# Feed-forward part: low halves of the weights by VectorE, eight and six weight buffers, the product one block behind

## The chip, the cores and the metric
One Trainium2 chip, 8 NeuronCores, each with TensorE (PE), VectorE (DVE), ScalarE (ACT), GpSimd (POOL) and SyncE (SP, which issues the DMAs here). All eight cores run the same program on their own share of the frames. The metric is the device time in microseconds of the slowest core. Nothing is exchanged between cores.

## The reference
One layer of a streaming encoder, for 2048 new frames of a prompt and 32 of a sample stream, width 1024, all in float32:
```
z = RMSNorm(x) @ W_in               -> conv group A, attention group B, S5 group C
x = x + mixed @ w_out               mixed = group-wise RMSNorm(A | B | C)
h = RMSNorm(x)
x = x + (silu(dwconv3(h @ w_gate)) * (h @ w_up)) @ w_down        width 2816
```
dwconv3 is a causal depthwise convolution with 3 taps and a bias. Its last two input rows are returned as state (new_ffn_conv), and the states of the other groups are returned too. The change concerns the last two lines.

## The kernel before
Each core computes 256 frames of the prompt and 4 of the sample, with 2 frames before each, 264 columns in all (MIX; FW = 262 without the first two). Activations lie transposed: 128 channels on the partitions, frames along the free dimension.

A float32 product is made from three fp32r passes (three_passes, L217 to L219): the stationary weights and the moving activations are each split in a high half, which is an fp32r copy, and a low half, what the copy leaves. Activations are split once. Weights are split as they come in, in units. A unit is 8 blocks of 128x128 (128x1024, 512 KB): 12 units for W_in, 8 for w_out (numbers 12 to 19), 44 for w_gate and w_up in turn (20 to 63; U_GU is 20), and 24 for w_down (64 to 87; U_DN is 64), three for each of the 8 output tiles with 8, 8 and 6 blocks. Unit n passes through these hands:
- SP: load(n), a DMA into raw[n % 4], waits until PE has used unit n-4 (s_used).
- ScalarE: hi(n), L693, raw to w_hi[n % 3], waits for the landing and until PE has used unit n-3.
- VectorE (L1005) or GpSimd (L553): lo(n), raw minus w_hi into w_lo, which has the same memory as raw. low_on_vector(n) says who: VectorE if n % 3 is 1 (or 4 <= n < 12), else GpSimd.
- PE waits for the low half of the unit (lowered(n)), makes 24 matmuls of it, 8 blocks by 3 passes, and adds 1 to s_used.

Each engine runs its instructions in the order in which they are written; waits are on semaphores by hand. So a hi or lo stands in its engine's queue at a place chosen in the code, three units ahead of PE (HI).

The out projection (units 12 to 19) makes one output tile a unit. VectorE adds it to the residual (L1445), scales it (x_gain, L1449), ScalarE squares it (L962) and makes its high half xf_hi (L954), VectorE its low half xf_lo (L1434). ScalarE's hi(U_OUT + o + 3) stands ahead of the square of tile o. Then PE sums the squares behind unit 21, ScalarE takes the root and VectorE the reciprocal r2 (L1456).

The gate/up stage runs over 22 blocks f of 128 of the 2816 channels, two units each (gate 20+2f, up 21+2f), with two sets of PSUM banks and of f_gate, f_a and f_u. VectorE in a block: f_gate = gate times r2 (L1461), left, the last two columns of both streams kept as state (L1463, 4 columns), the halo, the first two columns of both streams set from the past (L1467, 4 columns), a lo if it is its own, taps 1 and 0 into f_a (L1470, L1472), f_u = up times r2 (L1476), f_u = f_a times f_u (L1479), a lo if its own, h_lo (L1482). ScalarE: a hi, f_a = last tap and bias (L979, behind the halo), silu (L984, behind the taps), a hi, h_hi (L988, behind the product). PE takes the gate unit of block f when f_gate(f-2) has been read.

The down part has 8 output tiles of 66 matmuls over h_hi and h_lo; VectorE adds each to the residual (L1487), SP stores it. SP issues loads 16 to 87 in one loop after the stores of the states.

Of the kernel before, what the change touches and what calls it, by code (L numbers as in the profile page):

```python
# [17 lines left out]
F32 = mybir.dt.float32  # L18
# [6 lines left out]
P = 128  # L25
# [70 lines left out]
RAW, HI = 4, 3  # L96

# [4 lines left out]
def low_on_vector(n):  # L102

    return n % 3 == 1 or 4 <= n < NZ
# [129 lines left out]
def encoder_step(nc, w, out):  # L234
# [90 lines left out]

    uT = [A.sb(f"u_t{i}", [P, S_N]) for i in range(2)]
# [20 lines left out]
    jp = [a.sb(f"tile_power{i}", [P, PAIRS, PT]) for i in range(2)]  # L347
    v_at = A.sb("v_at", [P, LOC // CHUNK, P])
# [13 lines left out]
    h0 = [A.sb(f"h0_{i}", [P, PAIRS]) for i in range(2)]  # L362

# [38 lines left out]
    s_raw = [sem(f"w_in{i}") for i in range(RAW)]  # L402
# [29 lines left out]
    def unit(n):  # L432
        return s_raw[n % RAW], 16 * (n // RAW + 1)
# [16 lines left out]
    def _(sp):  # L450
        def load(n):
            if n >= RAW:

                sp.wait_ge(s_used, n - RAW + 1)
            c = unit_blocks(n) * P
            if n < U_OUT:
                src = w["w_z"][n]
            elif n < U_GU:
                src = w["w_o"][n - U_OUT]
            elif n < U_DN:  # L460
                src = w["w_gu"][n - U_GU]
# [3 lines left out]
            sp.dma_start(raw[n % RAW][:, 0:c], src).then_inc(s_raw[n % RAW], 16)  # L465
# [68 lines left out]
        for n in range(NZ + RAW, UNITS):  # L534
            load(n)
# [954 lines left out]
    def _(pe):  # L1490
        def z(u):
# [248 lines left out]
        for o, i0, i1 in [(0, 0, half), (1, 0, half), (0, half, KD), (1, half, KD)] + [(o, 0, KD) for o in range(2, KD)]:  # L1740
# [4 lines left out]
            for i in range(i0, i1):  # L1745
# [4 lines left out]
                ins = three_passes(pe, out_b[o % 2][:, 0:MIX], w_hi[n % HI][:, c], w_lo[n % RAW][:, c], xm_hi[:, k, :], xm_lo[:, k, :], i == 0, i == KD - 1)  # L1750
            if i1 == KD:
                ins.then_inc(s_used, 1)
        for f in range(NF):
            for s, (b, at, w_, done) in enumerate(((gate_b[f % 2], 0, MIX, s_fgate), (up_b[f % 2], BACK, FW, s_fup))):
# [4 lines left out]
                for k in range(KD):  # L1759
# [3 lines left out]
                    ins = three_passes(pe, b[:, 0:w_], w_hi[n % HI][:, c], w_lo[n % RAW][:, c], xf_hi[:, k, at:MIX], xf_lo[:, k, at:MIX], k == 0, k == KD - 1)  # L1763
# [5 lines left out]
        for o in range(KD):  # L1769
            if o >= 2:  # L1770
                pe.wait_ge(s_yadd, o - 1)
            for g in range(len(FG)):
                n = U_DN + len(FG) * o + g
                pe.wait_ge(*lowered(n))
                for i in range(FG[g]):
# [4 lines left out]
                    ins = three_passes(pe, down_b[o % 2][:, 0:FW], w_hi[n % HI][:, c], w_lo[n % RAW][:, c], h_hi[:, f, :], h_lo[:, f, :], f == 0, f == NF - 1)  # L1780
# [139 lines left out]
```

## Time and profile before
| | us |
|---|---|
| median of 2 runs | 572.47 (567.37 and 577.57) |
| the profiled execution | 568.86 |
| its span, slowest core (core 3) | 567.1 |
| spans of the 8 cores | 560.5 to 567.1 |

The span is from the first to the last instruction of a core; the time of the execution has 1.8 us around it. Rows are of core 3. Times are in us from the start of the span unless marked ns; "idle before" is time in which the engine did nothing ahead of the instruction, with what ended it. The granted clock of PE is 1.00 at 2.4 GHz and 0.50 at 1.2 GHz.

### The profile page before, as it was taken

Reading aid. Unit: us, or ns where it says so; the run is one execution under the profiler, and the core shown is the slowest. Engines: PE = TensorE matmul, PEld = TensorE weight load, DVE = VectorE, ACT = ScalarE, POOL = GpSimd, SP = SyncE. Lnnn points to the kernel's source line nnn. Section 1 sums busy time; section 2 is a strip of 40 time slices with the busy share of each in tenths; the row PEclk is TensorE's granted clock in tenths of the full one; section 3 lists DMA queues with packets and bytes.
Section 4 is the critical chain, followed back from the end, with each engine's and each line's share of the span. In section 5 each row is a group of like instructions: output and inputs, shape, how many; then the busy total and the mean of one; then the engine's idle time right before and its main releaser. Section 6 shows DMA issues by size and latency. Waiting matters only on the chain.

```text
span 567.1 us, 7645 instructions; the slowest of 8 cores (560.5 to 567.1 us)
## 1 busy us (share of the span) xinstructions
PE 452.4 (80%) x2930; PEld 404.3 (71%) x2930; DVE 412.5 (73%) x610; ACT 248.3 (44%) x441; POOL 266.6 (47%) x165
## 2 busy tenths in 40 slices
PE   0759667996975894758969878977977977999998
PEld 0657667985874653424569878977977977989997
DVE  3987999798899899995135876788787887852211
ACT  5657464742314252324473535434444444434241
POOL 3899812296439264490001353353553444363552
PEclk9979878997878686955857989999999999899999
DMA  8824830322112300000001534444444444456554
GB/s 213 260 55 114 281 90 1 114 74 70 57 61 75 132 2 0 2 0 0 3 0 44 179 113 150 132 133 143 150 149 149 139 137 149 125 141 175 172 178 131
DMA packets 20476, 60.85 MB, mean 107 GB/s; under 512 B 3240, under 2 KB 6088, under 8 KB 20312
## 3 DMA queue, kind: packets, MB, share of 16 engines
q1 hardware_dynamic: 20440, 60.36, 34.6%
q8 instruction: 23, 0.38, 0.3%
q14 instruction: 13, 0.11, 0.1%
HBM read 58.42 MB, written 1.98 MB: 107 GB/s over the span
## 4 chain that ended last, share of the span: by engine, by line
DVE 47%; PE 28%; ACT 10%; issue 7%; DMA 6%; POOL 1%; SPq 0%; ACTq 0%; DVEq 0%
PE bank L217 6%; PE bank L218 6%; PE bank L219 6%; DVE h_lo L1482 6%; DVE left L1463 5%; DVE w_lo L1005 5%; DVE sig L1041 4%; ACT w_hi L693 4%; DVE pre_ss L1085 3%; DVE pre_lo L1088 2%; DVE s_v L1279 2%; DVE s_t L997 2%; PE bank L1663 2%; DVE f_a L1470 2%; DVE f_a L1472 2%
## 5 line engine op out<-in xcount | busy, mean ns | idle before, releaser
L553 POOL TENSOR_TENSOR w_lo<-w_raw,w_hi 128x1024 fp32r<-128x1024 f32 (+1 forms) x54 | 129.5, 2406 | 222.7 <-ACT w_hi L693 222.6
L217 PE MATMUL bank<-xf_hi,w_hi 128*128 128x264 f32 (+1 forms) x352 | 105.6, 300 | 24.6 <-POOL w_lo L553 15.5
L693 ACT ACTIVATE w_hi<-w_raw 128x1024 fp32r<-128x1024 f32 (+1 forms) x88 | 90.6, 1031 | 53.8 <-DMA w_raw<-in_w_dn 32.5
L218 PE MATMUL bank<-xf_lo,w_hi 128*128 128x264 f32 (+1 forms) x352 | 103.7, 295 | 0.0
L219 PE MATMUL bank<-xf_hi,w_lo 128*128 128x264 f32 (+1 forms) x352 | 103.1, 293 | 0.0
L217 PEld LDWEIGHTS bank<-xf_hi,w_hi 128*128 128x128 f32 x352 | 69.8, 198 | 28.4 <-POOL w_lo L553 17.3
L218 PEld LDWEIGHTS bank<-xf_lo,w_hi 128*128 128x128 f32 x352 | 69.9, 199 | 0.0
L219 PEld LDWEIGHTS bank<-xf_hi,w_lo 128*128 128x128 f32 x352 | 69.9, 199 | 0.0
L217 PE MATMUL bank<-w_c_hi,pre_hi 128*128 128x256 f32 x112 | 38.6, 345 | 38.0 <-DVE pre_lo L1088 20.4
L1005 DVE TENSOR_TENSOR w_lo<-w_raw,w_hi 128x1024 fp32r<-128x1024 f32 x34 | 45.1, 1327 | 31.8 <-ACT w_hi L693 31.8
L217 PEld LDWEIGHTS bank<-w_c_hi,pre_hi 128*128 128x128 f32 x112 | 26.4, 236 | 39.7 <-issue 39.7
L217 PE MATMUL bank<-h_hi,w_hi 128*128 128x262 f32 x176 | 50.6, 287 | 3.1 <-POOL w_lo L553 2.5
L218 PE MATMUL bank<-h_lo,w_hi 128*128 128x262 f32 x176 | 50.2, 285 | 0.0
L219 PE MATMUL bank<-h_hi,w_lo 128*128 128x262 f32 x176 | 50.0, 284 | 0.0
L217 PE MATMUL bank<-x_hi,w_hi 128*128 128x320 f32 (+3 forms) x96 | 36.4, 379 | 14.9 <-issue 14.9
L1482 DVE TENSOR_TENSOR h_lo<-f_u,h_hi 128x262 fp32r<-128x262 f32 x22 | 34.3, 1561 | 10.6 <-ACT h_hi L988 10.6
L979 ACT ACTIVATE f_a<-f_gate,small 128x262 f32<-128x262 f32 x22 | 13.4, 608 | 59.6 <-DVE f_gate L1467 59.6
L627 POOL TENSOR_TENSOR s_t<-s_v,turn 128x1184 f32<-128x1184 f32 x4 | 14.7, 3674 | 51.6 <-ACT s_v L698 28.8
L218 PE MATMUL bank<-w_c_lo,pre_hi 128*128 128x256 f32 x112 | 36.4, 325 | 0.0
L219 PE MATMUL bank<-w_c_hi,pre_lo 128*128 128x256 f32 x112 | 36.3, 324 | 0.0
L217 PEld LDWEIGHTS bank<-h_hi,w_hi 128*128 128x128 f32 x176 | 33.2, 189 | 4.0 <-POOL w_lo L553 3.3
L1041 DVE SCALAR_TENSOR_TENSOR sig<-a,small,sig 128x320 f32<-128x320 f32 x29 | 35.1, 1210 | 0.8
(284 smaller groups left out, 1160.3 us busy)
## 6 DMA issues: line engine op xcount, KB each, us to landing
w_raw<-in_w_gu SPq DMA_DIRECT2D x44, 512.0 KB, 3.5
w_raw<-in_w_dn SPq DMA_DIRECT2D x16, 512.0 KB, 3.9
pre_raw<-in_x_pre SPq DMA_DIRECT2D x14, 512.0 KB, 7.1
w_raw<-in_w_z SPq DMA_DIRECT2D x12, 512.0 KB, 4.1
w_raw<-in_w_o SPq DMA_DIRECT2D x8, 512.0 KB, 3.6
w_raw<-in_w_dn SPq DMA_DIRECT2D x8, 384.0 KB, 3.2
x_own<-in_x_own SPq DMA_DIRECT2D x4, 480.0 KB, 12.2
x_res<-in_x_res SPq DMA_DIRECT2D x1, 1056.0 KB, 7.5
```

What stands on the lines that cost most here:

```text
L217: pe.matmul(out, s_hi, m_hi, start=first, stop=False)
L218: pe.matmul(out, s_hi, m_lo, start=False, stop=False)
L219: return pe.matmul(out, s_lo, m_hi, start=False, stop=last)
L553: pool.tensor_tensor(w_lo[n % RAW][:, 0:c], raw[n % RAW][:, 0:c], w_hi[n % HI][:, 0:c].bitcast(F32), ALU.subtract).then_inc(s_lo_pool, 1)
L627: pool.tensor_tensor(tt[2][:], vv[1][:], e[0], ALU.mult)
L693: act.activation(w_hi[n % HI][:, 0:c], raw[n % RAW][:, 0:c], ACT.Copy).then_inc(s_hi, 1)
L979: act.activation(x[:], fg[f % 2][:, BACK:MIX], ACT.Identity, scale=S["ftaps"][:, TAPS * f + 2:TAPS * f + 3], bias=S["fbias"][:, f:f + 1]). ...
L1005: dve.tensor_tensor(w_lo[n % RAW][:, 0:c], raw[n % RAW][:, 0:c], w_hi[n % HI][:, 0:c].bitcast(F32), ALU.subtract).then_inc(s_lo_dve, 1)
L1041: dve.scalar_tensor_tensor(out=acc[:], in0=av[t][:, k:k + CONV_N], scalar=c, in1=acc[:], op0=ALU.mult, op1=ALU.add).then_inc(s_conv, 1)
L1085: dve.tensor_reduce(pss[j % 2][:], pre_sq[:].rearrange("p k f -> p f k"), AX.X, ALU.add).then_inc(s_padd, 1)
L1463: dve.tensor_copy(left[:, f, :].rearrange("p (a b) -> p a b", b=BACK), spaced(g, MIX_P - BACK, MIX_S)).then_inc(s_kept, 1)
L1482: dve.tensor_tensor(h_lo[:, f, :], fu[f % 2][:], h_hi[:, f, :].bitcast(F32), ALU.subtract).then_inc(s_hlo, 1)
```

## The change
DEEP_FROM is unit 20, LEAD is 4. From unit 20 on raw has 8 buffers and w_hi 6. The new ones lie where buffers of the attention and S5 parts were, so SP waits for ten stores and the last low half of the mixed tiles before load 24. From unit 24 on every low half is VectorE's; GpSimd's last one is lo(23). hi and lo stand four units ahead of PE. left moves to ScalarE. The product of block f-1 stands behind the halo of block f, h_hi(f-1) behind f_a(f), h_lo(f-1) behind f_u(f). The slot tables (raw_slot, hi_slot) start again at unit 20, and the waits follow from the unit that used a slot last (slot_before). Elsewhere `n % HI` and `n % RAW` became hi_slot(n) and raw_slot(n).
```diff
+DEEP_FROM, DEEP_RAW, DEEP_HI = U_GU, 8, 6
+LEAD = 4
...
-    return n % 3 == 1 or 4 <= n < NZ
+    return n % 3 == 1 or 4 <= n < NZ or n >= U_GU + LEAD
+def raw_slot(n):
+    return n % RAW if n < DEEP_FROM else (n - DEEP_FROM) % DEEP_RAW
+def hi_slot(n):
+    return n % HI if n < DEEP_FROM else (n - DEEP_FROM) % DEEP_HI
+def slot_before(slot_of, n):
+    return max((m for m in range(n) if slot_of(m) == slot_of(n)), default=None)
...
+    a = Arena(nc, ut_at, v_at_from)
+    more_raw, more_lo = twins(a, "w_raw_more", "w_lo_more", DEEP_RAW - RAW, [P, KD * P])
+    raw, w_lo = raw + more_raw, w_lo + more_lo
+    w_hi = w_hi + [a.sb(f"w_hi_more{i}", [P, KD * P], F32R) for i in range(DEEP_HI - HI)]
...
-        return s_raw[n % RAW], 16 * (n // RAW + 1)
+        return s_raw[raw_slot(n)], 16 * sum(raw_slot(m) == raw_slot(n) for m in range(n + 1))
...
-            if n >= RAW:
-                sp.wait_ge(s_used, n - RAW + 1)
+            before = slot_before(raw_slot, n)
+            if before is not None:
+                sp.wait_ge(s_used, before + 1)
...
-        for n in range(NZ + RAW, UNITS):
+        for n in range(NZ + RAW, DEEP_FROM + RAW):
+            load(n)
+        sp.wait_ge(s_stored, 16 * (STORES - 1 - KD))
+        sp.wait_ge(s_mlo, KD)
+        for n in range(DEEP_FROM + RAW, UNITS):
...
-            if n >= HI:
-                act.wait_ge(s_used, n - HI + 1)
+            before = slot_before(hi_slot, n)
+            if before is not None:
+                act.wait_ge(s_used, before + 1)
...
-            act.activation(w_hi[n % HI][:, 0:c], raw[n % RAW][:, 0:c], ACT.Copy).then_inc(s_hi, 1)
+            act.activation(w_hi[hi_slot(n)][:, 0:c], raw[raw_slot(n)][:, 0:c], ACT.Copy).then_inc(s_hi, 1)
...
             new_hi(o)
-        for n in range(U_OUT + KD - 1 + HI, U_GU + 1 + HI):
+        for n in range(U_OUT + KD - 1 + HI, U_GU + LEAD):
             hi(n)
...
         act.activation(r2[:], norm_b[:, 0:MIX], ACT.Sqrt, bias=S["eps"]).then_inc(s_r2, 1)
+        def h_hi_out(f):
+            act.wait_ge(s_fmul, f + 1)
+            act.activation(h_hi[:, f, :], fu[f % 2][:], ACT.Copy).then_inc(s_hhi, 1)
         for f in range(NF):
-            n = U_GU + 2 * f
-            x = fa[f % 2]
-            if f == 0:
-                hi(n + 1 + HI)
-            elif f > 1:
-                hi(n + HI)
+            n, g, x = U_GU + LEAD + 2 * f, fg[f % 2], fa[f % 2]
+            act.wait_ge(s_fgate, f + 1)
+            act.activation(left[:, f, :].rearrange("p (a b) -> p a b", b=BACK), spaced(g, MIX_P - BACK, MIX_S), ACT.Copy).then_inc(s_kept, 1)
             act.wait_ge(s_halo, f + 1)
...
                 act.wait_ge(s_fmul, f - 1)
-            act.activation(x[:], fg[f % 2][:, BACK:MIX], ACT.Identity, scale=S["ftaps"][:, TAPS * f + 2:TAPS * f + 3],
+            act.activation(x[:], g[:, BACK:MIX], ACT.Identity, scale=S["ftaps"][:, TAPS * f + 2:TAPS * f + 3],
                            bias=S["fbias"][:, f:f + 1]).then_inc(s_c1, 1)
-            if f < 2:
-                hi(n + 2 - f + HI)
+            if f:
+                h_hi_out(f - 1)
+            hi(n)
             act.wait_ge(s_fconv, f + 1)
             act.activation(x[:], x[:], ACT.Silu).then_inc(s_fsilu, 1)
-            if f > 1:
-                hi(n + 1 + HI)
-            act.wait_ge(s_fmul, f + 1)
-            act.activation(h_hi[:, f, :], fu[f % 2][:], ACT.Copy).then_inc(s_hhi, 1)
-        for n in range(U_DN + HI, UNITS):
+            hi(n + 1)
+        h_hi_out(NF - 1)
+        for n in range(U_DN + LEAD, UNITS):
             hi(n)
...
         chain.link(dve.reciprocal(r2[:], r2[:]))
+        def gate_times_up(f):
+            dve.wait_ge(s_fup, f + 1)
+            dve.wait_ge(s_fsilu, f + 1)
+            dve.tensor_tensor(fu[f % 2][:], fa[f % 2][:], fu[f % 2][:], ALU.mult).then_inc(s_fmul, 1)
+        def h_rest(f):
+            dve.wait_ge(s_hhi, f + 1)
+            dve.tensor_tensor(h_lo[:, f, :], fu[f % 2][:], h_hi[:, f, :].bitcast(F32), ALU.subtract).then_inc(s_hlo, 1)
         for f in range(NF):
...
             dve.wait_ge(s_used, n + 1)
+            if f >= 2:
+                dve.wait_ge(s_kept, 1 + f - 1)
             dve.tensor_tensor(g[:], gate_b[f % 2][:, 0:MIX], r2[:], ALU.mult).then_inc(s_fgate, 1)
             dve.wait_ge(s_fgate, f + 1)
-            dve.tensor_copy(left[:, f, :].rearrange("p (a b) -> p a b", b=BACK), spaced(g, MIX_P - BACK, MIX_S)).then_inc(s_kept, 1)
...
             dve.scalar_tensor_tensor(out=edge, in0=edge, scalar=S["later"], in1=past, op0=ALU.mult, op1=ALU.add).then_inc(s_halo, 1)
-            lo(n + HI)
+            if f:
+                gate_times_up(f - 1)
+            lo(n + LEAD)
             dve.wait_ge(s_c1, f + 1)
...
             dve.tensor_tensor(fu[f % 2][:], up_b[f % 2][:, 0:FW], r2[:, BACK:MIX], ALU.mult).then_inc(s_fup, 1)
-            dve.wait_ge(s_fup, f + 1)
-            dve.wait_ge(s_fsilu, f + 1)
-            dve.tensor_tensor(fu[f % 2][:], x[:], fu[f % 2][:], ALU.mult).then_inc(s_fmul, 1)
-            lo(n + 1 + HI)
-            dve.wait_ge(s_hhi, f + 1)
-            dve.tensor_tensor(h_lo[:, f, :], fu[f % 2][:], h_hi[:, f, :].bitcast(F32), ALU.subtract).then_inc(s_hlo, 1)
+            if f:
+                h_rest(f - 1)
+            lo(n + 1 + LEAD)
+        gate_times_up(NF - 1)
+        h_rest(NF - 1)
         for o in range(KD):
             for n in range(len(FG)):
-                lo(U_DN + len(FG) * o + n + HI)
+                lo(U_DN + len(FG) * o + n + LEAD)
             dve.wait_ge(s_used, U_DN + len(FG) * (o + 1))
```

## Rows read from the trace of the kernel before

**Rows 1.** The page: busy time by engine; the chain that ended last, by engine.
```profile
PE 452.4 (80%) x2930; PEld 404.3 (71%) x2930; DVE 412.5 (73%) x610; ACT 248.3 (44%) x441; POOL 266.6 (47%) x165
...
DVE 47%; PE 28%; ACT 10%; issue 7%; DMA 6%; POOL 1%; SPq 0%; ACTq 0%; DVEq 0%
```

**Rows 2.** Windows: gate/up stage (columns PE, PEld, DVE, ACT, POOL; PEclk, DMA share, GB/s).
```profile
343.69:496.35 152.66, 130.50 (x990) 126.94 (x989) 122.73 (x183) 68.92 (x105) 65.50 (x28) 0.96 0.44 142
```

**Rows 3.** Waits between 344 and 502 us (total, times, longest).
```profile
POOL w_lo L553 <- ACT w_hi L693: 93.1, 23, 7.3
...
PE bank L217 <- POOL w_lo L553: 15.5, 9, 2.2
```

**Rows 4.** Groups by form, 344 to 502 us: two VectorE lines.
```profile
L1482 DVE TENSOR_TENSOR h_lo<-f_u,h_hi 128x262 fp32r<-128x262 f32 x21 | 32.5, 1548 | 10.1 <-ACT h_hi L988 10.1
L1463 DVE COPY left<-f_gate 128x4 f32<-128x4 f32 x22 | 27.2, 1236 | 0.8
```

**Rows 5.** Timeline at 445 us: GpSimd and VectorE.
```profile
444.58 2.58 POOL L553 TENSOR_TENSOR w_lo<-w_raw,w_hi 128x1024 fp32r<-128x1024 f32 x1
444.83 0.42 DVE L1461 TENSOR_TENSOR f_gate<-bank,x_rstd 128x264 f32<-128x264 f32 x1
...
445.28 1.90 DVE L1463 COPY left<-f_gate 128x4 f32<-128x4 f32 x1
```

**Rows 6.** Timeline, one block without GpSimd: VectorE and ScalarE, interleaved by start.
```profile
438.45 0.22 DVE L1467 SCALAR_TENSOR_TENSOR f_gate<-f_gate,small 128x4 f32<-128x4 f32 x1
...
438.59 1.22 DVE L1005 TENSOR_TENSOR w_lo<-w_raw,w_hi 128x1024 fp32r<-128x1024 f32 x1
...
438.70 0.61 ACT L979 ACTIVATE f_a<-f_gate,small 128x262 f32<-128x262 f32 x1 [2.16 <-DVE f_gate L1467]
...
439.72 0.48 DVE L1470 SCALAR_TENSOR_TENSOR f_a<-f_gate,small,f_a 128x262 f32<-128x262 f32 x1
...
440.24 0.49 DVE L1472 SCALAR_TENSOR_TENSOR f_a<-f_gate,small,f_a 128x262 f32<-128x262 f32 x1
...
440.77 0.42 ACT L984 ACTIVATE f_a<-f_a 128x262 f32<-128x262 f32 x1 [1.46 <-DVE f_a L1472]
...
441.10 1.04 ACT L693 ACTIVATE w_hi<-w_raw 128x1024 fp32r<-128x1024 f32 x1
```

**Rows 7.** Timeline of VectorE: first and last f_gate, four sums of the down part.
```profile
343.69 0.43 DVE L1461 TENSOR_TENSOR f_gate<-bank,x_rstd 128x264 f32<-128x264 f32 x1
...
496.35 0.43 DVE L1461 TENSOR_TENSOR f_gate<-bank,x_rstd 128x264 f32<-128x264 f32 x1
...
506.16 0.43 DVE L1487 TENSOR_TENSOR x_res<-x_res,bank 128x262 f32<-128x262 f32 x1 [1.12 <-PE bank L219]
...
531.76 0.43 DVE L1487 TENSOR_TENSOR x_res<-x_res,bank 128x262 f32<-128x262 f32 x1 [2.60 <-PE bank L219]
...
556.04 0.43 DVE L1487 TENSOR_TENSOR x_res<-x_res,bank 128x262 f32<-128x262 f32 x1 [2.04 <-PE bank L219]
...
564.45 0.43 DVE L1487 TENSOR_TENSOR x_res<-x_res,bank 128x262 f32<-128x262 f32 x1 [7.98 <-PE bank L219]
```

**Rows 8.** Timeline of ScalarE in block 1.
```profile
350.88 0.61 ACT L979 ACTIVATE f_a<-f_gate,small 128x262 f32<-128x262 f32 x1 [1.17 <-DVE f_gate L1467]
351.39 1.04 ACT L693 ACTIVATE w_hi<-w_raw 128x1024 fp32r<-128x1024 f32 x1
```

**Rows 9.** Timeline, end of the out projection: four engines.
```profile
323.74 0.36 PE L217 MATMUL bank<-xm_hi,w_hi 128*128 128x264 f32 x1 [0.87 <-DVE x_res L1445]
...
324.35 1.05 ACT L693 ACTIVATE w_hi<-w_raw 128x1024 fp32r<-128x1024 f32 x1
...
330.27 2.39 POOL L553 TENSOR_TENSOR w_lo<-w_raw,w_hi 128x1024 fp32r<-128x1024 f32 x1 [1.64 <-ACT w_hi L693]
...
330.43 2.38 DVE L1449 TENSOR_SCALAR x_gain<-x_res,small 128x264 f32<-128x264 f32 x1
...
333.30 0.43 DVE L1434 TENSOR_TENSOR xf_lo<-x_gain,xf_hi 128x264 fp32r<-128x264 f32 x1 [0.49 <-ACT xf_hi L954]
```

More of the change, by code:

```diff
@@ L324, in encoder_step @@
     xm_hi, xm_lo = (a.sb(f"xm_{n}", [P, KD, MIX], F32R) for n in ("hi", "lo"))
+    ut_at = A.at
     uT = [A.sb(f"u_t{i}", [P, S_N]) for i in range(2)]
@@ L347, in encoder_step @@
     jp = [a.sb(f"tile_power{i}", [P, PAIRS, PT]) for i in range(2)]
+    v_at_from = A.at
     v_at = A.sb("v_at", [P, LOC // CHUNK, P])
@@ L401, in encoder_step @@
     s_wglu, s_xres, s_bias_in, s_relw, s_mask_in = sem("w_glu_in"), sem("x_res_in"), sem("bias_in"), sem("rel_out"), sem("mask_in")
-    s_raw = [sem(f"w_in{i}") for i in range(RAW)]
+    s_raw = [sem(f"w_in{i}") for i in range(DEEP_RAW)]
     s_hi, s_lo_pool, s_lo_dve, s_used = sem("w_hi"), sem("w_lo_pool"), sem("w_lo_dve"), sem("w_used")
@@ L464, in load @@
                 src = w["w_dn"][o, :, sum(FG[:g]) * P:sum(FG[:g]) * P + c]
-            sp.dma_start(raw[n % RAW][:, 0:c], src).then_inc(s_raw[n % RAW], 16)
+            sp.dma_start(raw[raw_slot(n)][:, 0:c], src).then_inc(s_raw[raw_slot(n)], 16)
         def load_pre(j):
@@ L552, in lo @@
             pool.wait_ge(s_hi, n + 1)
-            pool.tensor_tensor(w_lo[n % RAW][:, 0:c], raw[n % RAW][:, 0:c], w_hi[n % HI][:, 0:c].bitcast(F32), ALU.subtract).then_inc(s_lo_pool, 1)
+            pool.tensor_tensor(w_lo[raw_slot(n)][:, 0:c], raw[raw_slot(n)][:, 0:c], w_hi[hi_slot(n)][:, 0:c].bitcast(F32), ALU.subtract).then_inc(s_lo_pool, 1)
         def op(o, x, y, how):
@@ L1004, in lo @@
             dve.wait_ge(s_hi, n + 1)
-            dve.tensor_tensor(w_lo[n % RAW][:, 0:c], raw[n % RAW][:, 0:c], w_hi[n % HI][:, 0:c].bitcast(F32), ALU.subtract).then_inc(s_lo_dve, 1)
+            dve.tensor_tensor(w_lo[raw_slot(n)][:, 0:c], raw[raw_slot(n)][:, 0:c], w_hi[hi_slot(n)][:, 0:c].bitcast(F32), ALU.subtract).then_inc(s_lo_dve, 1)
         def wc_gain(i):
@@ L1497, in z @@
                 c = slice(k * P, (k + 1) * P)
-                ins = three_passes(pe, b[:, 0:n], w_hi[u % HI][:, c], w_lo[u % RAW][:, c], x_hi[:, k, at:at + n], x_lo[:, k, at:at + n],
+                ins = three_passes(pe, b[:, 0:n], w_hi[hi_slot(u)][:, c], w_lo[raw_slot(u)][:, c], x_hi[:, k, at:at + n], x_lo[:, k, at:at + n],
                                    k == 0, k == KD - 1)
@@ L1749, in _ @@
                 c = slice(k * P, (k + 1) * P)
-                ins = three_passes(pe, out_b[o % 2][:, 0:MIX], w_hi[n % HI][:, c], w_lo[n % RAW][:, c], xm_hi[:, k, :], xm_lo[:, k, :], i == 0, i == KD - 1)
+                ins = three_passes(pe, out_b[o % 2][:, 0:MIX], w_hi[hi_slot(n)][:, c], w_lo[raw_slot(n)][:, c], xm_hi[:, k, :], xm_lo[:, k, :], i == 0, i == KD - 1)
             if i1 == KD:
@@ L1762, in _ @@
                     c = slice(k * P, (k + 1) * P)
-                    ins = three_passes(pe, b[:, 0:w_], w_hi[n % HI][:, c], w_lo[n % RAW][:, c], xf_hi[:, k, at:MIX], xf_lo[:, k, at:MIX], k == 0, k == KD - 1)
+                    ins = three_passes(pe, b[:, 0:w_], w_hi[hi_slot(n)][:, c], w_lo[raw_slot(n)][:, c], xf_hi[:, k, at:MIX], xf_lo[:, k, at:MIX], k == 0, k == KD - 1)
                 ins.then_inc(s_used, 1)
@@ L1779, in _ @@
                     c = slice(i * P, (i + 1) * P)
-                    ins = three_passes(pe, down_b[o % 2][:, 0:FW], w_hi[n % HI][:, c], w_lo[n % RAW][:, c], h_hi[:, f, :], h_lo[:, f, :], f == 0, f == NF - 1)
+                    ins = three_passes(pe, down_b[o % 2][:, 0:FW], w_hi[hi_slot(n)][:, c], w_lo[raw_slot(n)][:, c], h_hi[:, f, :], h_lo[:, f, :], f == 0, f == NF - 1)
                 ins.then_inc(s_used, 1)
```

## The prediction

> **What bounds the kernel now.** I read the page's shares first, then windows by stage, then the waits of the gate/up stage, then its instructions one by one. The page shows no full engine: PE 80%, VectorE 73%, GpSimd 47%, and a last chain that is nearly half VectorE [rows 1]. The 21 intervals between the first and the last f_gate of the feed-forward part take 152.66 us, 7.27 us a block, with VectorE busy 122.73 us and TensorE idle for 22 us at a mean granted clock of 0.96 of the upper level, 2.4 GHz [rows 2]. The reader is to see there that VectorE looks like the bound. The waits say what TensorE lacks: it stands 15.5 us before L217 for GpSimd's low halves, while GpSimd itself stands 93.1 us for ScalarE's high halves [rows 3]. So GpSimd is short of input, and ScalarE is late because it stands in its own queue.
>
> Where VectorE's time goes: h_lo of 262 columns takes 1.55 us on average and the 4-column copy into left 1.24 us [rows 4]. Their own lengths are far less. At 445.28 the copy takes 1.90 us and ends with GpSimd's w_lo (444.58 + 2.58 = 447.16), while f_gate, which reads PSUM, takes 0.42 inside the same GpSimd instruction [rows 5]. Without GpSimd beside them, 4-column and 262-column instructions take 0.22 and 0.49 [rows 6]. The VectorE instructions that read their operands from SBUF are held until GpSimd is through. The change takes GpSimd out, so h_lo gives back about 1.1 us a block and left leaves VectorE altogether, against 29 low halves that come to it in the gate/up stage.
>
> **The change: VectorE's own work.** One low half costs VectorE 1.13 us (438.59 to 439.72, [rows 6]). A block then holds two of them (2.26), f_gate 0.45, the halo 0.14, two taps (0.52 each), and three instructions of 262 columns at some 0.42: 5.2 us. TensorE needs 66 matmuls per 8.09 us in the down part, where it hardly waits (531.76 to 556.04 is three outputs, 24.28 us, [rows 7]), so 0.1226 us a matmul and 5.88 us for the 48 of a block. By busy shares the block would fall to 5.9 us. The order of the two queues says otherwise.
>
> **The loop between VectorE and ScalarE.** In the new order VectorE's first lo of block f (unit 24+2f) waits for hi(24+2f), which ScalarE issues in the same block behind left, f_a and h_hi(f-1); f_a waits for the halo of this block. VectorE's second lo (25+2f) waits for hi(25+2f), which ScalarE issues behind silu(f), and silu waits for the second tap, which stands behind the first lo. The next f_gate stands behind the second lo. That is a closed ring; neither 8 raw nor 6 high buffers open it, since no wait in it is for a buffer. Its length, from start to start:
> f_gate to halo 0.45 (444.83 to the next dependent start 445.28, [rows 5]); halo to f_a 0.25 (438.45 to 438.70); f_a to the next ScalarE instruction 0.51 (350.88 to 351.39, [rows 8]); h_hi(f-1) 0.33, taken from silu, which has the same 262 columns (440.77 to 441.10); hi to its lo 1.08 (1.04 and a hand-over of 0.04, the 0.25 of halo to f_a less the 0.21 that the halo takes); lo to tap 1.13; tap to tap 0.52; tap to silu 0.53; silu to hi 0.33; hi to lo 1.08; lo to f_gate 1.13; all terms without a group of their own are from [rows 6]. Sum 7.34 us.
> Beside the ring and hidden by it: the product of block f-1 starts 0.14 behind the halo, at 0.59, and is through at 1.02; h_hi comes up at 1.21, so 0.19 of cover is left, and a later product would lengthen the ring one for one. f_u and h_lo(f-1) run from about 4.7 to 5.5, and the second lo comes at 6.2. Left on ScalarE starts at 0.46 and f_a could not start before 0.70. The nearest ScalarE row is silu with a slot of 0.33, which would give 0.79, so left costs 0 to 0.09 us a block; I take 0, because a 4-column instruction moves 1/65 of silu's columns.
> The Trainium skill ("ScalarE: Activation LUTs", What ACT_TABLE_LOAD costs) gives an immediate ACTIVATE 186 ns + 0.833 ns a column, and 93 ns of overlap back to back: an estimated 0.10 us slot for 4 columns, which would end at 0.56. By it left costs nothing.
> TensorE: unit 24+2f can start at 3.8 of block f (2.62 + 1.2) and is needed for f_gate(f+2) at 14.7, so it stands idle some 1.4 us a block but isn't on the ring. It loses nothing by that unless its clock falls (below).
>
> **Block 0.** It has no h_hi(f-1) in it: 7.34 - 0.33 = 7.01. A ScalarE table load for Silu falls between hi(24) and silu, where VectorE works for over 2 us. Then 20 blocks of 7.34 = 146.8. Together 153.8 against 152.66: +1.15 us.
>
> **Ahead of it.** The slot tables change at the seam. hi(20) now waits for the end of unit 18 and hi(21) for unit 19 (before, units 17 and 18), because buffers 0 and 1 of three were last used by those. ScalarE has them in its queue ahead of the squares and high halves of x, and behind them stand xf_lo and the PE's first gate unit. Unit 18 starts at 323.74 and ends about 2.94 later, 326.7, with its result about 326.9; hi(20) was at 324.35 [rows 9]. So it moves 2.55 us later, GpSimd's lo(20) moves to 328.0 to 330.4 and holds xf_lo(5) instead of x_gain(5); hi(21) moves to 329.9 and GpSimd's lo(21) from 330.27 to 331.0, and x_gain(6), which was held for 2.38 us then, is held until it ends again, so xf_lo(6) comes at about 334.1 instead of 333.30: +0.8 us. Bounds: 0 if the stalls fall between instructions, +2.55 if the whole delay comes through. hi(23) loses its wait, which gains nothing, as the sum of squares comes later. SP's new waits (ten stores, the last mixed low half) concern work that ended before 310 us, and loads 24 to 27 go out behind load 23, where they have over 10 us; mean DMA share here is 0.44 [rows 2]. I cost the queue at 0. If that cover were gone, one load is late by at most a block.
>
> **Down part.** x_res(0) comes 9.81 us after the last f_gate (496.35 to 506.16) and x_res(7) at 564.45, 58.29 us for seven outputs of which undisturbed ones take 8.09 [rows 7]: 56.6, so 1.65 us is waiting for GpSimd's low halves. VectorE makes them in time (three times 1.13 per 8.09), so this goes: -1.65 (0 if it is DMA that remains). First output: in block 21 the first unit has 768 columns, so hi and lo are some 0.25 shorter each and the ring ends at 6.86; there stand product (+0.47 to h_hi), h_hi (+0.45 to h_lo) and h_lo (0.43), done at 8.2; the last 3 matmuls 0.37 and 0.28 for the result: 8.85 instead of 9.81, -0.95. Here the one-block delay is paid once, openly.
>
> **Sum.** +0.8 + 1.15 - 0.95 - 1.65 = -0.65 us, span 566.4. The profiled execution took 568.86 us (1.8 around its span of 567.1), so 568.2 us for the same conditions. That is 0.7% under the median of the two runs shown (572.47), which lie 1.8% apart; I forecast no change.
>
> **Rivals.**
> (1) The ring doesn't bind, TensorE does. The block is then 5.88: 20 x (7.34 - 5.88) = 29 us less, 539 us. For it: busy shares, 1.07 us of stall per block in left alone going away. Against it: the order in the code leaves no way for hi(24+2f) to come before f_a(f). It needs ScalarE to be ahead by a block. The Trainium skill ("Perfetto Trace Analysis", Identifying the Most-Contended Engine) would have the engine of highest occupancy eased first, and reads a gap that repeats as a possible lack of buffers; both point to 539, as the change eases VectorE and doubles buffers. Chance 8%; another 3% for a ring shorter by over 0.5 us.
> (2) Slower: TensorE's clock falls in the gate/up stage. TensorE now idles twice a block, and before it ran there at 0.96 [rows 2], so 8% of the time at the lower level (1.2 GHz). A block costs TensorE 5.88 + 5.88 s, s being the share of its work at the lower level, and it passes 7.34 from s = 0.25 on. At s = 0.5 it is 8.8: 20 x 1.5 = +29 us, 597; at s = 0.35 +12, 580. Against it: the same idle share as before, cut in shorter pieces. Chance 7%.
> (3) VectorE's instructions are still held although GpSimd is out (the change doesn't do what it says of contention): the product at 1.5 us would push h_hi by 0.9, and h_lo at 1.55 would start at 5.1 and end 0.4 behind the second hi: 1.3 a block, +26 us, 594. Against it: unheld rows next to held ones in the same blocks. Chance 4%.
> (4) The ring as computed: 78%. Its own range is 20 x (-0.1 to +0.15), head 0 to 2.55, down part 0 to -1.65: 565 to 573.
>
> **Numbers.** 568.2 us. Two per cent, about what a measurement here can tell from no change, is 11 us. Faster by more than that is (1): 0.11; slower (2) and (3): 0.11; within 0.78. The range takes the likeliest case with the spread of the two runs shown above it and a little of both sides: 561 to 576.
>
> **What would show it.** Right: f_gate to f_gate 7.3 to 7.4 in every block, without the old pattern of unequal blocks; VectorE idle before w_lo for ScalarE's w_hi twice a block, some 1.6 us and 0.7; h_lo near 0.43; GpSimd idle after lo(23); PE's waits all on VectorE's w_lo; first f_gate about 1 us later; x_res in the down part every 8.1 with no gap. Wrong: a block under 7.0 (then something in the ring overlaps), a clock under 0.8 in the stage, or w_hi waiting for DMA there.

## The result, and the profile after

The changed kernel takes 572.34 us (median of 11 runs, 570.95 to 574.85), the kernel before 567.0 (10 runs); the ratio is 1.0104, 95% interval 1.0085 to 1.0122. So it is slower by 1%, 5.9 us by the ratio, where I had forecast 0.65 us less. The profiled execution spans 570.8 us on core 4. In some executions, of the experiments above all, the cores of one die are granted a lower clock and take longer; a ratio is of executions without that, and where a kernel had too few of them I give the medians of all its executions.

The page after, busy time by engine and VectorE's and GpSimd's slices ([rows 1] answer to the first):

```profile
PE 455.4 (80%) x2930; PEld 402.2 (70%) x2930; DVE 406.5 (71%) x631; ACT 251.7 (44%) x463; POOL 165.5 (29%) x122
...
DVE  4987998798899899993135875666666666674540
...
POOL 3999812385539073680001340000000000000000
```

In the feed-forward part GpSimd is now empty and VectorE is busy for some six tenths of every slice; TensorE still has 80%.

Windows of core 4, from the first f_gate on (columns as in [rows 2]): the gate/up stage, its last block up to TensorE's resumption, 4 us behind it, the rest.

```profile
346.96:501.37 154.41, 133.71 (x1013) 124.87 (x1011) 103.00 (x188) 73.49 (x126) 0.00 (x0) 1.00 0.44 142
501.37:510.00 8.63, 5.78 (x40) 5.28 (x41) 5.52 (x12) 4.53 (x9) 0.00 (x0) 0.98 0.39 109
510.00:514.00 4.00, 4.00 (x23) 4.00 (x23) 3.90 (x5) 3.44 (x5) 0.00 (x0) 0.61 0.43 131
514.00:570.80 56.80, 54.17 (x444) 53.95 (x442) 20.82 (x24) 14.87 (x15) 0.00 (x0) 1.00 0.45 129
```

The stage takes 154.41 us where it took 152.66. VectorE lost 19.7 us of busy time in it and nothing came of that. The intervals of f_gate were 6.9, 7.1 and 8.2 in turn before; now they are 7.05 once, 7.36 nineteen times and 7.50 once, the same on all eight cores.

The ring in block 20, VectorE and ScalarE of the timeline (start, length, engine; idle before and its end in brackets; rows that answer to [rows 5, 6]):

```profile
494.48 0.21 ACT L1007 ACTIVATE left<-f_gate 128x4 f32<-128x4 f32 x1 [1.64 <-DVE f_gate L1505]
494.74 0.61 ACT L1011 ACTIVATE f_a<-f_gate,small 128x262 f32<-128x262 f32 x1
495.25 0.40 ACT L1002 ACTIVATE h_hi<-f_u 128x262 fp32r<-128x262 f32 x1
495.56 1.04 ACT L724 ACTIVATE w_hi<-w_raw_more 128x1024 fp32r<-128x1024 f32 x1
498.82 0.42 ACT L1017 ACTIVATE f_a<-f_a 128x262 f32<-128x262 f32 x1 [2.22 <-DVE f_a L1517]
499.15 1.04 ACT L724 ACTIVATE w_hi_more<-w_raw_more 128x1024 fp32r<-128x1024 f32 x1
```

```profile
494.02 0.43 DVE L1505 TENSOR_TENSOR f_gate<-bank,x_rstd 128x264 f32<-128x264 f32 x1
...
496.63 1.23 DVE L1036 TENSOR_TENSOR w_lo_more<-w_raw_more,w_hi 128x1024 fp32r<-128x1024 f32 x1 [1.59 <-ACT w_hi L724]
497.78 0.48 DVE L1515 SCALAR_TENSOR_TENSOR f_a<-f_gate,small,f_a 128x262 f32<-128x262 f32 x1
498.30 0.49 DVE L1517 SCALAR_TENSOR_TENSOR f_a<-f_gate,small,f_a 128x262 f32<-128x262 f32 x1
498.70 0.42 DVE L1521 TENSOR_TENSOR f_u<-bank,x_rstd 128x262 f32<-128x262 f32 x1
499.05 0.42 DVE L1496 TENSOR_TENSOR h_lo<-f_u,h_hi 128x262 fp32r<-128x262 f32 x1
500.23 1.23 DVE L1036 TENSOR_TENSOR w_lo_more<-w_raw_more,w_hi_more 128x1024 fp32r<-128x1024 f32 x1 [0.76 <-ACT w_hi_more L724]
501.37 0.43 DVE L1505 TENSOR_TENSOR f_gate<-bank,x_rstd 128x264 f32<-128x264 f32 x1
```

Read it crosswise: f_gate 494.02, f_a 494.74, h_hi 495.25, hi 495.56, lo 496.63, taps 497.78 and 498.30, silu 498.82, hi 499.15, lo 500.23, f_gate 501.37. Each starts when the one before it is through, on the other engine or in its own queue. VectorE stands 1.59 and 0.76 us before its two lo. h_lo takes 0.42 (1.55 before, [rows 4]), left 0.21 on ScalarE, hidden behind the halo.

Where the 5.9 us are, by the profiled executions. Behind the first f_gate: gate/up +1.7, and from the last f_gate to the last x_res 66.9 against 68.0 (means of the cores; before they lay between 66.6 and 71.4, now all between 66.8 and 66.9), so -1.1. Ahead of it: from the first x_res of the out projection to the first f_gate a core took 33.4 to 35.8 us, mean 34.7; now 35.3 to 39.2, mean 37.7. That is +3.0 on average, +3.5 between the slowest of each, and the largest term. Together some 3.6 to 4.1. The profiled executions themselves lie 3.7 us apart (568.86 and 572.6), so these terms cover them. The other 2 us are in no stretch of the traces: the profiled execution of the kernel before was 1.9 us over the median of the ten runs, that of the change 0.3 over its own. Code ahead of the out projection is the same, and its length differs by several us from core to core in both.

### The profile page after: what moved, and what is told of

It reads as the page before. It is cut to its first block, busy times and chain, and to the rows that moved or that the text cites. A ratio compares the mean times of both kernels' runs of the same rounds, so it can differ in the third digit from the quotient of the medians.

```text
span 570.8 us, 7663 instructions; the slowest of 8 cores (560.8 to 570.8 us)
## 1 busy us (share of the span) xinstructions
PE 455.4 (80%) x2930; PEld 402.2 (70%) x2930; DVE 406.5 (71%) x631; ACT 251.7 (44%) x463; POOL 165.5 (29%) x122
## 4 chain that ended last, share of the span: by engine, by line
DVE 37%; PE 33%; ACT 14%; issue 12%; DMA 4%; SPq 0%; DVEq 0%; ACTq 0%
PE bank L234 8%; PE bank L235 7%; PE bank L236 7%; DVE sig L1072 4%; ACT w_hi_more L724 4%; ACT w_hi L724 4%; DVE w_lo L1036 3%; DVE pre_ss L1116 3%; DVE w_lo_more L1036 3%; DVE pre_lo L1119 2%; DVE s_v L1310 2%; DVE s_t L1028 2%; PE bank L1707 2%; DVE f_a L1517 2%; DMA pre_raw<-in_x_pre 2%
## 5 line engine op out<-in xcount | busy, mean ns | idle before, releaser
L234 PE MATMUL bank<-xf_hi,w_hi 128*128 128x264 f32 (+1 forms) x184 | 55.6, 302 | 14.2 <-DVE w_lo_more L1036 5.8
L234 PE MATMUL bank<-xf_hi,w_hi_more 128*128 128x262 f32 (+1 forms) x168 | 49.8, 296 | 9.3 <-DVE w_lo L1036 5.3
L236 PE MATMUL bank<-xf_hi,w_lo 128*128 128x264 f32 (+1 forms) x192 | 55.1, 287 | 0.0
L235 PE MATMUL bank<-xf_lo,w_hi 128*128 128x264 f32 (+1 forms) x184 | 52.9, 287 | 0.0
L724 ACT ACTIVATE w_hi<-w_raw 128x1024 fp32r<-128x1024 f32 (+1 forms) x38 | 39.3, 1039 | 29.2 <-PE bank L236 24.8
L234 PEld LDWEIGHTS bank<-xf_hi,w_hi 128*128 128x128 f32 x184 | 35.3, 192 | 19.0 <-DVE w_lo_more L1036 8.1
L235 PE MATMUL bank<-xf_lo,w_hi_more 128*128 128x262 f32 (+1 forms) x168 | 47.6, 284 | 0.0
L1036 DVE TENSOR_TENSOR w_lo<-w_raw,w_hi 128x1024 fp32r<-128x1024 f32 (+1 forms) x28 | 36.7, 1319 | 14.9 <-ACT w_hi L724 14.9
L236 PE MATMUL bank<-xf_hi,w_lo_more 128*128 128x264 f32 (+1 forms) x160 | 45.4, 284 | 0.0
L235 PE MATMUL bank<-x_lo,w_hi 128*128 128x320 f32 (+3 forms) x96 | 35.1, 365 | 0.0
L236 PE MATMUL bank<-x_hi,w_lo 128*128 128x320 f32 (+3 forms) x96 | 34.9, 363 | 0.0
```

The costliest lines, as they stand in the source:

```text
L234: pe.matmul(out, s_hi, m_hi, start=first, stop=False)
L235: pe.matmul(out, s_hi, m_lo, start=False, stop=False)
L236: return pe.matmul(out, s_lo, m_hi, start=False, stop=last)
L724: act.activation(w_hi[hi_slot(n)][:, 0:c], raw[raw_slot(n)][:, 0:c], ACT.Copy).then_inc(s_hi, 1)
L1036: dve.tensor_tensor(w_lo[raw_slot(n)][:, 0:c], raw[raw_slot(n)][:, 0:c], w_hi[hi_slot(n)][:, 0:c].bitcast(F32), ALU.subtract).then_inc(s_l ...
```

## The experiments

Two things were to be told apart: is the 7.36 us block the order of two queues or the load of an engine, and what made the start and the end of the stage late. "Head" is the time from the first x_res of the out projection to the first f_gate, mean of the eight cores; "stage" is first to last f_gate.

| run | ratio to before (interval) or medians | head | stage | last f_gate to last x_res |
|---|---|---|---|---|
| before | 1 | 34.7 | 152.7 | 68.0 |
| the change | 1.0104 (1.0085 to 1.0122) | 37.7 | 154.4 | 66.9 |
| e1_ring | 551.0 against 569.5 us | 37.8 | 124.7 to 129.6 | 68.7 to 71.7 |
| e2_only_vector | 549.2 against 569.5 us | 34.5 | 128.2 to 133.2 | 67.8 to 71.7 |
| e3_slots | 1.0015 (0.9993 to 1.0038) | 35.0 | 154.4 | 67.1 to 71.1 |
| e4_seam | 1.0027 (1.0004 to 1.0051) | 33.9 | 154.4 | 68.5 to 69.6 |
| e5_all | 0.9393 (0.9371 to 0.9416) | 34.2 | 117.2 | 67.3 |
| e6_shallow | 1.0087 (1.0057 to 1.0116) | 37.2 | 154.4 | 66.9 |
| e7_ring_pool | 547.8 against 566.9 us | 37.2 | 122.5 | 65.9 to 68.5 |
| e8_same_block | 1.0074 (1.0049 to 1.0099) | 37.2 | 155.2 | 64.1 to 65.6 |
| e9_all_vec | 0.9327 (0.9299 to 0.9355) | 31.9 | 117.2 | 67.3 |
| e10_all_again | 0.9362 (0.9325 to 0.9399) | 34.4 | 117.2 | 67.3 |
| e11_only_vector_again | 0.9468 (0.9441 to 0.9496) | 34.6 | 122.0 to 125.4 | 65.1 to 66.8 |
| e12_ring_again | 0.9401 (0.9375 to 0.9427) | 37.1 | 117.2 | 67.3 |

e1 to e4 ran together on one chip, so did e5 to e8, and e9 to e12, each group with the kernel before beside it. Times are compared closely within a group only. Head, stage and the last column are of one profiled execution each.

**Opening the ring (e1).** The edit, in ScalarE's order:
```diff
-        for n in range(U_OUT + KD - 1 + HI, U_GU + LEAD):
+        for n in range(U_OUT + KD - 1 + HI, U_GU + LEAD + 1):
...
                 h_hi_out(f - 1)
-            hi(n)
+            hi(n + 1)
             act.wait_ge(s_fconv, f + 1)
             act.activation(x[:], x[:], ACT.Silu).then_inc(s_fsilu, 1)
-            hi(n + 1)
+            hi(n + 2)
```


> The changed kernel with ScalarE's high halves one place earlier in its queue: one more hi ahead of the root, then hi(25+2f) between h_hi(f-1) and silu, hi(26+2f) behind silu. No instruction is added or taken away. Ring theory (the 7.36 us block is the closed chain VectorE-ScalarE, not a full engine): VectorE no longer waits for hi, its own work is 4.8 us a block, TensorE becomes the bound at 5.9, 20 blocks x 1.46 = 29 us less, and at the end of the stage TensorE's 2.6 us stop and the clock drop behind it go (another 4 to 7): 536 us. Rival, an engine is full (VectorE's 31 instructions or the DMA supply): the block stays at 7.2 to 7.4 and the time at 570 to 573. Rival, half: DMA or TensorE's clock takes over at some 6.5: 553.

Measured 551.0 us against 569.5. The ring theory holds: the same instructions, one place apart, and the stage falls by 25 to 30 us (by 37 in e12, the same kernel on another chip). The first blocks go down to 4.83, VectorE's own length, until TensorE has no lead left. Less than forecast came because TensorE, now the bound, was granted a lower clock. Windows of core 5 of e1 (columns as in [rows 2]):

```profile
360.00:400.00 40.00, 40.00 (x299) 40.00 (x298) 31.19 (x57) 22.55 (x39) 0.00 (x0) 0.81 0.50 165
400.00:440.00 40.00, 40.00 (x298) 40.00 (x298) 30.82 (x58) 21.48 (x39) 0.00 (x0) 0.81 0.50 165
```

and of core 0 of e10_all_again:

```profile
350.00:390.00 40.00, 40.00 (x331) 40.00 (x330) 36.00 (x68) 25.73 (x45) 0.00 (x0) 1.00 0.56 175
390.00:430.00 40.00, 40.00 (x332) 40.00 (x331) 33.55 (x63) 24.24 (x42) 0.00 (x0) 1.00 0.59 182
```

TensorE is full in all four. In e1 it is granted 0.81 and makes 299 matmuls in 40 us, in e10 1.00 and 331: blocks of 6.47 and 5.83.

**One edit on the kernel before (e2).**
```diff
-    return n % 3 == 1 or 4 <= n < NZ
+    return n % 3 == 1 or 4 <= n < NZ or n >= U_GU + 4
```


> The kernel before with one edit: every low half from unit 24 on by VectorE. Order, 4 raw and 3 high buffers, left and product stay. Ring theory: in the order of before the first hi of a block stands ahead of f_a, so the ring is f_gate 0.45, left and halo 0.22, lo 1.13, tap 0.52, to silu 0.53, silu 0.33, hi 1.08, lo 1.13, h_lo 0.34 = 5.73, just under TensorE's 5.88; with no held instruction left the block is 5.9 to 6.2 and the time 537 to 545. Rival (3 high buffers are too few when every low half waits for VectorE): 6.8 to 7.4, 560 to 570. Rival (VectorE needs the product moved to have room): over 7.4.

549.2 us, at a clock as low as that of e1 and without its longer head. So the low halves alone, in the old order with 4 and 3 buffers, bring what the whole change doesn't: there the first hi of a block stands ahead of f_a, and the ring is 5.73 by the same rows. e11 shows it at full clock, with most blocks at 5.74 to 5.75.

**The seam (e3, e4).** e3 renumbers the high buffers, e4 adds a wait:
```diff
-    return n % HI if n < DEEP_FROM else (n - DEEP_FROM) % DEEP_HI
+    return n % HI if n < DEEP_FROM else (2, 0, 1, 3, 4, 5)[(n - DEEP_FROM) % DEEP_HI]
...
         for n in range(U_OUT + KD - 1 + HI, U_GU + LEAD):
+            if n == U_GU + 3:
+                act.wait_ge(s_used, U_GU + 1)
             hi(n)
```


> The changed kernel with the high buffers renumbered from unit 20 on so that units 20, 21, 22 take the buffers of 17, 18, 19: hi(20) and hi(21) wait for units 17 and 18 as before the change. Theory: of the 3.0 us (mean of the cores) by which the first f_gate came later behind the first x_res, this takes 1.5 to 2 back: 570.5 us. The last square still stands behind lo(23) on GpSimd. Rival (the later start is a chance of clock and cores): no change, 572.3.

> e3_slots and hi(23) waits again for unit 20, as before the change, so that GpSimd's lo(23) starts behind VectorE's last sum of squares and doesn't hold it. Theory: the first f_gate comes 34.7 us behind the first x_res again (37.7 now, 34.7 before), another 1 to 1.5 us against e3: 569.3 us. Rival (the last square isn't on the path, TensorE's unit 21 is): as e3.

The head goes from 37.7 (37.8 in e1, which has the seam of the change and ran beside these two) to 35.0 and 33.9: 2.7 us were the two waits of hi(20) and hi(21), and putting the wait of hi(23) back took another 1.1. The ratios fall from 1.0104 to 1.0015 and 1.0027; e3 and e4 can't be told apart by time, and on their chip the down part was granted 0.81 in places, which the changed kernel's record was not. How it looks in the changed kernel, timeline of core 4:

```profile
329.52 1.06 ACT L724 ACTIVATE w_hi<-w_raw 128x1024 fp32r<-128x1024 f32 x1 [4.94 <-PE bank L236]
330.49 0.41 ACT L993 ACTIVATE x_sq<-x_res 128x264 f32<-128x264 f32 x1
330.80 0.41 ACT L985 ACTIVATE xf_hi<-x_gain 128x264 fp32r<-128x264 f32 x1
```

```profile
331.24 2.08 DVE L1465 TENSOR_TENSOR xf_lo<-x_gain,xf_hi 128x264 fp32r<-128x264 f32 x1 [3.81 <-ACT xf_hi L985]
...
334.04 2.07 DVE L1480 TENSOR_SCALAR x_gain<-x_res,small 128x264 f32<-128x264 f32 x1
...
340.68 2.60 DVE L1472 TENSOR_TENSOR x_rstd<-x_rstd,x_sq 128x264 f32<-128x264 f32 x1
```

```profile
340.53 2.46 POOL L583 TENSOR_TENSOR w_lo<-w_raw,w_hi_more 128x1024 fp32r<-128x1024 f32 x1 [4.58 <-ACT w_hi_more L724]
```

hi(20) (329.52) stood 4.94 us before TensorE's unit 18, with the square and high half of x behind it; VectorE stood 3.81 us for those. Then GpSimd's lo(23) started 0.15 us ahead of the last sum of squares and held it for 2.2 us. In e4, as before, GpSimd is behind it and the same sum takes 0.43.

What this second hold costs depends on TensorE, which adds up the squares behind unit 21. Its matmuls of them (L1812) in the changed kernel, core 4, and in e3, core 0:

```profile
343.96 0.61 PE L1812 MATMUL bank<-x_rstd,small 128*128 128x264 f32 x2
```

```profile
337.49 0.71 PE L1812 MATMUL bank<-x_rstd,small 128*128 128x264 f32 x2 [0.73 <-DVE x_rstd L1472]
```

In e3 this core's TensorE runs at 1.00 here and stands 0.73 us for VectorE's sum: the first f_gate comes 9.2 us behind the last x_res of the out projection, and 8.2 in e4. In the changed kernel the held sum is through at 343.28, but TensorE had fallen to 0.50 and comes to the squares at 343.96 without a stop. There the first f_gate is 9.7 us behind. So it is, or later, on nearly every core whose TensorE falls to 0.50 here, whether the sum is held or not: on four of eight cores before the change (the other four have 8.2) and on two in e4, without a hold; on all eight in the changed kernel with it and in e6 without it, where lo(23) is VectorE's (9.5 to 10.8, mean 9.8 in both). So in the changed kernel the hold was hidden.

**Both (e5, e10), and the ring alone again (e12).**

> e1_ring and e4_seam together. Theory: both gains add, since the one lies ahead of the first f_gate and the other behind it: first f_gate 34 us behind the first x_res (37.8 in e1), gate/up 125 to 129 as in e1, 551.0 - 3.8 = 547 us. Rival: TensorE, which runs without a stop in e1 at a granted clock of 0.81 for most of the stage, gives the gain back in clock: 550 to 551.

> e5_all once more, on the chip of e9, e11 and e12. Theory: the gain of 6% is the ring's and the seam's, and depends on the granted clock: 0.94 of before where the clock stays at 1.00 in the gate/up stage, 0.96 to 0.965 where it goes to 0.81 there (blocks of 5.83 or 6.47).

> e1_ring once more, on the chip of e10. Theory: 3 to 4 us over e10_all_again (the seam), 0.6 to 0.7%; in e1 and e5 they stood 19 us apart, which would be the clock of two chips, not the kernels. Rival: the seam has a price behind it too (10 us or more).

e5 gave 531.95 us, 0.939 of before, far under the 547 expected: every interval from the sixth on is 5.81 to 5.86, as the clock stayed at 1.00 in the stage. On one chip e10 and e12 give 0.9362 and 0.9401, 2.2 us apart though with intervals that overlap, for a head that is 2.7 us longer in e12. So of the 19 us between e1 and e5 only these are the kernel's; the others go with the granted clock. The ratio of 0.96 expected for the low clock stands on e1 and e2 only, since e10 never had it in the stage.

**Buffers (e6), e11, and GpSimd's place (e7, e9).** e6 is the changed kernel with `DEEP_RAW, DEEP_HI = 4, 3` and `LEAD = 3`.

> The changed kernel with 4 raw and 3 high buffers from unit 20 on and a lead of 3, the order within a block unchanged. Ring theory: no wait of the ring is for a buffer, so the block stays 7.36 and the time 570 to 573, the first f_gate as late as in the changed kernel or 1 us earlier, since lo(23) is VectorE's here. Rival (the buffers carry part of the block): hi(24+2f) waits for unit 21+2f, the block goes to 7.8 to 8.5 and the time to 580 to 595.

The stage is 154.4 us with 4 and 3 buffers as with 8 and 6. In this order the buffers bought nothing in the stage.

> e2_only_vector once more, on the chip of e10. Theory: where the clock stays at 1.00 its blocks are 5.8 to 6.0 too, so it is within 1% of e10_all_again, and deeper buffers, left on ScalarE and the moved product buy almost nothing. Rival: with three high buffers TensorE stops now and then, 1.5 to 3% over e10.

0.9468 against 0.9362: the rival's side, 1.1%, though under its 1.5. The waits of e11, core 7 (total, times, longest):

```profile
ACT w_hi L693 <- DMA w_raw<-in_w_gu: 14.0, 14, 2.7
DVE w_lo L1005 <- ACT w_hi L693: 11.5, 23, 1.9
```

At TensorE's pace four raw buffers are short now and then: in 122 us ScalarE waits 14 us for weights. That the 1.1% is the buffers' is argued from this and not shown, as e11 has the old order, left and product too; no run has the open ring with 4 and 3 buffers.

e7 is e1 with the old division (`or n >= U_GU + LEAD` taken out of low_on_vector).

> e1_ring with GpSimd making two of three low halves as before the change. Theory: in e1 VectorE works 4.8 us a block; 1.33 low halves of 1.13 less are 3.3, and each of GpSimd's 1.33 instructions of 2.4 us holds one or two of VectorE's for some 2 us: 6.0, so close to TensorE's 5.9 to 6.5 of e1: 552 to 558 us. Rival (the holding is what cost 7.27 before, and the ring only hides it): 7.0 or more a block, 565 to 570. Rival (holding costs nothing once the ring is open): 551 as e1.

Its profiled execution, at a clock of 1.00 in the stage, took 540.8 us. Its blocks are 4.65, 7.25 and 5.77 in turn, 5.9 on average, 122.5 for the stage. VectorE's halo of 4 columns in e7, by form:

```profile
L1510 DVE SCALAR_TENSOR_TENSOR f_gate<-f_gate,small 128x4 f32<-128x4 f32 x21 | 36.0, 1714 | 0.7
```

It is held to 1.71 us on average (0.22 alone), and still the stage is 30 us shorter than before. So the holding by GpSimd, on which I laid weight when I read [rows 4], costs 5 us of stage here (122.5 against the 117.2 of e5). Opening the ring alone was worth 37 us of stage (154.4 to 117.2, e12).

e9 is e5 with `n >= U_OUT + HI` in low_on_vector and lo(23) behind VectorE's last square.

> e5_all with the low halves of units 15 to 23 by VectorE too (those of GpSimd among them were 15, 17, 18, 20, 21, 23). Theory: x_gain and xf_lo are no longer held (2.0 to 2.4 us instead of 0.36 to 0.43), the interval from x_res to x_res falls from 3.6 to 4.0 to about 3.3, and the first f_gate comes 3 to 5 us earlier behind the first x_res: ratio to before 0.93 where e5_all had 0.939, if both are measured at the same clock. Rival (the out projection waits for ScalarE's place in the chain of x_res, square and hi): no change against e5_all.

0.9327 against 0.9362 on the same chip, intervals that overlap; the head is 31.9 instead of 34.4. x_gain takes 0.36 and xf_lo 0.43 there. It is the fastest version of this study, 529.6 us where before is 567.6.

**The product one block behind (e8).**
```diff
-            if f:
-                gate_times_up(f - 1)
             lo(n + LEAD)
...
-            if f:
-                h_rest(f - 1)
+            gate_times_up(f)
             lo(n + 1 + LEAD)
...
+            h_rest(f)
```
and on ScalarE h_hi_out(f) behind hi(n + 1).

> The changed kernel with product, h_hi and h_lo of block f in block f again: product behind f_u, h_hi behind the second hi, h_lo behind the second lo. Ring theory: h_hi (0.31) leaves the ring and h_lo (0.34) enters it, so the block stays 7.35 to 7.40; at the end h_lo(21) comes some 2 us earlier, so TensorE's stop of 2.6 us shrinks to about 0.6: 569.5 to 571. Rival (the one-block delay took the product out of the chain, which is what it is for): product and silu come back, 7.8 to 8.2 a block, 580 to 590.

The block is 7.39 instead of 7.36: h_hi left the ring and h_lo came in, and the delay was worth 0.03 us a block. The first block was dearer, 7.40 instead of 7.05. At the end it costs: TensorE's stop is 2.61 us with the delay and 1.8 without, and the last x_res comes 64.1 to 65.6 us behind the last f_gate instead of 66.9. In e8 two cores keep a clock of 1.00 behind the stop and have 64.1; the other six fall to 0.50 and have 65.6. So the fall costs 1.5 us. In the changed kernel all eight fall. Timeline of TensorE, core 4:

```profile
509.64 0.57 PE L234 MATMUL bank<-h_hi,w_hi_more 128*128 128x262 f32 x1 [2.61 <-DVE h_lo L1496]
...
511.75 0.42 PE L234 MATMUL bank<-h_hi,w_hi_more 128*128 128x262 f32 x1
511.97 0.42 PE L235 MATMUL bank<-h_lo,w_hi_more 128*128 128x262 f32 x1
```

Behind the stop the pitch is 0.22 us, 1.8 times the 0.122 of full clock: it resumed at the lower level, 1.2 GHz, and the window from 510 on above has 0.61 on average. VectorE, same core, makes three low halves before the first sum of the down part:

```profile
510.10 3.23 DVE L1036 TENSOR_TENSOR w_lo<-w_raw,w_hi 128x1024 fp32r<-128x1024 f32 x3 [0.52 <-ACT w_hi L724]
513.25 0.42 DVE L1531 TENSOR_TENSOR x_res<-x_res,bank 128x262 f32<-128x262 f32 x1
```

## Why the prediction missed

- **The block** (step "the loop between VectorE and ScalarE"): 7.34 predicted, 7.36 measured, 7.05 for block 0 (7.01 predicted). Every term is within 0.02 of its row after. Left costs nothing. The 189 ns estimated from the Trainium skill ("ScalarE: Activation LUTs", What ACT_TABLE_LOAD costs) agree with the 0.21 us of its row; a slot of 0.10 us can't be read there, as f_a waits for the halo anyway. VectorE's own work, which I had put at 5.2 us a block, is 4.83 (e1), as instructions of 262 columns take a slot of some 0.35; no term of the ring hung on that sum. The stage was +1.7 instead of +1.15: 0.4 of it from the last digit of 7.36 times 20, 0.15 from one block of 7.50 that comes on every core and that I didn't explain.
- **Ahead of it** failed: one term was too small and one was missing. I gave +0.8 with bounds of 0 and +2.55; it was +3.0: 2.1 between the first and the last x_res of the out projection (25.7 to 27.9) and 0.9 behind (8.9 to 9.8). The first is the wait of hi(20) and hi(21), which e3 takes back (25.7 again). I had placed TensorE's unit 18 by the one core I had read, where it ran at full clock. On core 4 of the changed kernel TensorE had idled 2.63 us ahead of unit 17, and its 72 matmuls of units 17 to 19 took 10.2 us, where full clock makes 8.8. Before, ScalarE's queue didn't hang on that; with the new slots it does. On cores 1, 3 and 5 the step from x_res(5) to x_res(6) grew by 1.0, near what I had worked out, on core 2 by 1.5, and on 0, 4, 6 and 7 by about 3; the mean clock of the out projection was 0.94 on these four and 1.00 on the other four. The second, 0.9, had no term in my sum: behind the last x_res TensorE fell to half clock on all eight cores, before the change on four. For the missing wait I had written "hi(23) loses its wait, which gains nothing". In e3, at full clock, it costs the 1.0 us between 9.2 and 8.2; in the changed kernel the low clock hides it. Why TensorE's clock falls there on some cores and not on others stays open.
- **Down part** failed too: -2.6 predicted, -1.1 measured. The time of h_lo(21) was right (8.2 us behind the last f_gate). The path behind it was not: the first x_res came at 11.9 us and not at 8.85, since three low halves stand ahead of it in VectorE's queue. That is hidden, as TensorE went on, and what counts is when TensorE is through. What I left out is that its stop of 2.6 us, at a place where TensorE is the bound, is followed by a low clock, 1.5 us by e8; my 65.5 becomes 67.0, and 66.9 was measured. Before, TensorE stopped there for 1.4 us and kept 1.00 on all eight cores. (e6 has 66.9 as well, but by another path: its clock stays at 1.00, and TensorE waits for low halves until 10.0 us.) My clock rival looked at the wrong place: in the stage the granted clock was 1.00, higher than before, and never came near its point of decision. It also took a matmul at half clock as twice as long; it was 1.8 times.
- **The rivals.** That TensorE would bind at 5.88 if ScalarE were ahead by a block is what e5, e10 and e12 show, with 5.83; it didn't happen in the change for the reason given. The rule of the Trainium skill ("Perfetto Trace Analysis", Identifying the Most-Contended Engine) to ease the engine of highest occupancy would have given 539 us for this change; VectorE lost 19.7 us of busy time and the kernel nothing. Where the ring is shorter than TensorE's block it pays: e2's edit does only that and gets 0.947 (e11). And its reading of a gap that repeats as a lack of buffers ("Perfetto Trace Analysis", Optimization Strategy) did not hold here: VectorE stood 1.59 and 0.76 us in each block with 8 and 6 buffers, and the stage is the same with 4 and 3 (e6).
- The measured 1% lies within the 2% that I had called no change, but on the other side of nothing than my sum; 0.65 less against 5.9 more is in the two steps above, 0.6 us of stage, and the 2 us by which the executions that were profiled differ from the medians.
- Open: the 7.50 block, and why TensorE's clock fell behind the out projection on eight cores instead of four.

## What to carry to other kernels

Where two engines hand work to each other in fixed orders, add up the ring, start to start, around both queues before counting anyone's busy time: buffers and freed engines shorten nothing until one hand-over is put a turn earlier. When slot numbers start again at a seam, write down for each unit what its wait was and what it is now, and who stands behind it in the queue, a wait that disappears included. Try the smallest part of a change alone; here one line on the old kernel gave 5% and the whole lost 1%.

## What the runs showed of the hardware

- A third granted clock, 0.81, between the two levels: core 5 of e1 had it for all of the 80 us shown, while in e5, e9, e10 and e12 TensorE was as full and kept 1.00. The Trainium skill ("TensorE: Matmul & The Clock Gate", Seeing it yourself) names a peak-current limiter that gives 13/16 of the clock, 1.95 GHz; the granted 0.81 agrees. The pitch grew less than the clock fell, from 0.122 to 0.1347 us, 1.10 times. Why some runs meet it and others don't, these runs don't tell.
- What TensorE's stop at the start of the down part did to its clock: 1.4 us before the change, and 1.00 kept on all eight cores; 1.8 us in e8, and a fall to 0.50 on six; 2.6 us in the change, and a fall on all eight. By e8 the fall cost 1.5 us. These are three kernels with one such place each, so they give no rule.
- A 4-column instruction of VectorE took 1.7 us on average with GpSimd at work beside it (e7) and 0.2 without.
